# Moving the modulation sums of a transformer block to other stages, with x's tiles scaled on VectorE

### What is the reference?

```python
def first_block(x, c, positions, w_in, w_a, w_b, w_o, w_ada, b_ada, g_mix, g_ffn, ...):
    c_act = jax.nn.silu(c)
    for layer in range(DEPTH):
        mod = c_act @ w_ada[layer] + b_ada[layer]
        sh1, sc1, gt1, sh2, sc2, gt2 = jnp.split(mod[:, None, :], N_MOD, axis=-1)
        h = rmsnorm(x, g_mix[layer]) * (1 + sc1) + sh1
        x = x + (1 + gt1) * mixer(h, positions, w_in[layer], w_a[layer], w_b[layer], w_o[layer])
        h = rmsnorm(x, g_ffn[layer]) * (1 + sc2) + sh2
        x = x + (1 + gt2) * conv_ffn(h, w_up[layer], conv_w[layer], conv_b[layer], w_down[layer])
    return rmsnorm(x, g_final)
```

### Which lines change?

POOL's multiplication of x's tiles by the inverse root goes; VectorE does it, one tile per weight row, after the first of that row's two sums. The first row's weights are rounded before the root; its second sum is taken ahead of its tile. The sixteen scale biases become one VectorE instruction, and ScalarE's copies of c go to row 2. Of the 192 late sums, "sb" takes 64 instead of 48, the indexer none instead of 12, "dsa" 32 instead of 36, "merge" 64 instead of 96, and "wo" 32 instead of none, through a ring of their own; the totals of the last third of the rows are made after "wo".

```diff
             square_tiles(T, range(KD), lambda k: x1[:, k, :])
+            round_unit("ga", 0, 0)
             norm_root(act, T)
-            act.wait_ge(c_ready, 1)
-            for n in range(2):
-                nc.scalar.activation(c_chunk[n], c_all[:, n * LATE:(n + 1) * LATE], ACT.Copy).then_inc(c_ready, 1)
             act.wait_ge(params_in, 16)
+            act.wait_ge(rms_ready, 1)
...
-            for k in range(KD):
-                last = nc.scalar.activation(mod[:, 2, k:k + 1], param("b_ada", KD + k), ACT.Identity, scale=param("g_mix", k),
-                                            bias=param("g_mix", k))
-            step(last)
             modulation(0)
             for k in range(KD):
-                round_unit("ga", k, 0)
+                if k:
+                    round_unit("ga", k, 0)
+                if k == 2:
+                    act.wait_ge(c_ready, 1)
+                    for n in range(2):
+                        nc.scalar.activation(c_chunk[n], c_all[:, n * LATE:(n + 1) * LATE], ACT.Copy).then_inc(c_ready, 1)
                 act.wait_ge(h_scaled, k + 1)
...
+            def scale_tile(k):
+
+                nc.vector.tensor_tensor(hT[:, k, 0:T], x1[:, k, :], rms[:, 0:T], ALU.mult).then_inc(h_scaled, 1)
             ada_sum(0)
             ada_sum(1)
+            dve.wait_ge(params_in, 16)
+            nc.vector.scalar_tensor_tensor(mod[:, 2, :], param("b_ada", KD, 2 * KD), 1.0, param("g_mix"), ALU.add, ALU.mult)
             for k in range(KD):
                 if k + 1 < KD:
                     ada_sum(2 * k + 2)
+                if k:
+                    scale_tile(k)
                 rest_unit("ga", k, 0)
                 if k == 0:
                     norms["dve"] += 1
                     dve.wait_ge(rooted, norms["dve"])
                     nc.vector.reciprocal(rms[:, 0:T], rms[:, 0:T]).then_inc(rms_ready, 1)
+                    ada_sum(3)
+                    dve.wait_ge(rms_ready, 1)
+                    scale_tile(0)
                 dve.wait_ge(h_hi, k + 1)
                 nc.vector.tensor_tensor(hlo[:, k, 0:T], hT[:, k, 0:T], hhi[:, k, 0:T].bitcast(F32), ALU.subtract).then_inc(h_lo, 1)
-                if k + 1 < KD:
+                if 0 < k < KD - 1:
                     ada_sum(2 * k + 3)
...
-                late(0, i, 0, 3)
+                late_sb(i, last, 0, 4)
                 rest_unit("sb", 4, i)
...
-                late(1, 0, 3 * s + 3, 3 * s + 6)
...
-                late_merge(i, 0, 6 if last else 3)
+                late_merge(i, 0, 4 if last else 2)
...
-            by_rows_dve("wo", lambda u, i: [tile(mergedT, i * 4 + u)])
+            by_rows_dve("wo", lambda u, i: [tile(mergedT, i * 4 + u)], beside=late_wo)
             add_gated("wo", mod[:, 2, :])
             rest_half("up", 1, 0, 0)
+            dve.wait_ge(late_used, 4 * LATE_ROWS)
+            late_total(2 * KD, LATE_ROWS)
...
-            pool.wait_ge(rms_ready, 1)
-            for k in range(KD):
-                nc.gpsimd.tensor_tensor(hT[:, k, 0:T], x1[:, k, :], rms[:, 0:T], ALU.mult).then_inc(h_scaled, 1)
             pool.wait_ge(phase_done, 3 * 2)
...
-            for c in range(2):
-                repeat(pool, 4, lambda i: late_loads(i * LATE_I + c * LATE_ROWS, LATE_I, lambda j: (i * LATE_I + (2 * KD + j), c),
-                                                     first(i) and c == 0))
-            repeat(pool, 8, lambda i: late_loads(i * LATE_I + 2 * LATE_ROWS, LATE_I,
-                                                 lambda j: (i * (LATE_I // 2) + (2 * KD + j // 2), 2 + j % 2)))
+            repeat(pool, 3, lambda i: late_loads(i * KD, KD, lambda j: (i * KD + (2 * KD + j), 0), first(i)))
+            late_loads(3 * KD, KD, lambda j: (2 * KD + j, 1))
+            late_loads(4 * KD, 2 * KD, lambda j: (3 * KD + j, 1))
+            repeat(pool, 8, lambda i: late_loads(i * 8 + LATE_MERGE, 8, lambda j: (i * 4 + (2 * KD + j // 2), 2 + j % 2)))
+            pool.wait_ge(merged, KD)
+            repeat(pool, 4, lambda i: late_loads(i * 8 + LATE_WO, 8, lambda j: (i * 4 + (4 * KD + j // 2), 2 + j % 2), ring_=wo_ring))
```

More of the change, by code:

```diff
@@ L35 @@
 LATE_ROWS = 3 * KD
-LATE_I = LATE_ROWS // 4
+LATE_MERGE = 4 * 16 + 2 * 16
+LATE_WO = LATE_MERGE + 8 * 8
 SBUF_START = 16512
@@ L512, in ada_tile @@
             return work[:, u % ADA_SLOTS * D:(u % ADA_SLOTS + 1) * D]
+        wo_ring = work[:, 0:NSLOT * LATE].rearrange("p (a n) -> p a n", a=NSLOT)
         past, seen = const("past"), const("seen")
@@ L1797, in merge @@
                 if last:
-                    act.wait_ge(late_used, 4 * LATE_ROWS)
+                    act.wait_ge(late_used, LATE_WO)
                     for u in range(2):
@@ L2199, in _, with late_sum @@
             dve.wait_ge(c_ready, 3)
-            def late_sum(before, j, c, cs, at):
+            def late_sum(before, j, c, cs, at, ring_=late_ring):
                 n = j % NSLOT
@@ L2205, in late_sum, with late, late_sb, late_dsa @@
                 to = late_sums[:, c, at:at + 1] if isinstance(at, int) else late_sums[:, c, bass.ds(at, 1)]
-                nc.vector.scalar_tensor_tensor(late_ring[:, n, :], late_ring[:, n, :], 1.0, cs, ALU.mult, ALU.mult,
+                nc.vector.scalar_tensor_tensor(ring_[:, n, :], ring_[:, n, :], 1.0, cs, ALU.mult, ALU.mult,
                                                accum_out=to).then_inc(late_used, 1)
-            def late(c, i, j0, j1):
+            def late(c, before, row, j0, j1):
                 for j in range(j0, j1):
-                    late_sum(i * LATE_I + c * LATE_ROWS, j, c, c_chunk[c], i * LATE_I + j)
+                    late_sum(before, j, c, c_chunk[c], row + j)
+            def late_sb(i, last, j0, j1):
+                late(1 if last else 0, i * KD, 0 if last else i * KD, j0, j1)
+            def late_dsa(i, j0, j1):
+                late(1, 4 * KD + 12 * (i - 1), KD + 12 * (i - 1), j0, min(j1, LATE_MERGE - 4 * KD - 12 * (i - 1)))
             def late_merge(i, j0, j1):
                 for j in range(j0, j1):
-                    late_sum(i * LATE_I + 2 * LATE_ROWS, j, 2 + j % 2, c_late[2 + j % 2],
-                             i * (LATE_I // 2) + j // 2)
+                    late_sum(i * 8 + LATE_MERGE, j, 2 + j % 2, c_late[2 + j % 2], i * 4 + j // 2)
+            def late_wo(i, j0, j1):
+                for j in range(j0, j1):
+                    late_sum(i * 8 + LATE_WO, j, 2 + j % 2, c_late[2 + j % 2], i * 4 + (j // 2 + 2 * KD), wo_ring)
             def late_up(row, c):
@@ L2257, in sb @@
                     turn(2)
-                late(0, i, 3, 6)
+                late_sb(i, last, 4, 8)
                 rest_unit("sb", 5, i)
@@ L2263, in sb @@
                     turn(3)
-                late(0, i, 6, 9)
+                late_sb(i, last, 8, 12)
                 ahead(rest_unit, "sb", i, last)
-                late(0, i, 9, LATE_I)
+                late_sb(i, last, 12, KD)
             rotated(dve, 4, sb)
@@ L2283, in _ @@
             sb_masked(4)
-            late(1, 0, 0, 3)
             dve.wait_ge(sines, 4)
@@ L2396, in dsa @@
                     rest_unit("dsa", 2, i)
-                late(1, i, 0, 3)
+                late_dsa(i, 0, 3)
                 rest_unit("dsa", 3, i)
@@ L2403, in dsa @@
                 dsa_probs(i)
-                late(1, i, 3, 6)
+                late_dsa(i, 3, 6)
                 rest_unit("dsa", 5, i)
@@ L2407, in dsa @@
                 rope(kT[:].rearrange("p a t -> p (a t)"), bank[:, 1, :], 2 * T, tabs128, 64, k2_read, i + 1)
-                late(1, i, 6, 9)
+                late_dsa(i, 6, 9)
                 ahead(rest_unit, "dsa", i, last)
-                late(1, i, 9, LATE_I)
+                late_dsa(i, 9, 12)
                 if split:
@@ L2414, in _ @@
             step.settle()
-            with dve.Fori(2, 3) as i:
-                dsa(i, False)
+            dsa(2, False)
             dsa(3, True)
@@ L2440, in merge @@
                     y_rest(1)
-                late_merge(i, 6 if last else 3, 12 if last else 6)
+                late_merge(i, 4 if last else 2, 8 if last else 4)
                 dve.wait_ge(gates_landed, 16 if first(i) else 32)
@@ L2451, in merge @@
                 else:
-                    late_merge(i, 6, 9)
+                    late_merge(i, 4, 6)
                 multiplied(dve, "merge", 3, i)
@@ L2462, in merge @@
                 if not last:
-                    late_merge(i, 9, 12)
+                    late_merge(i, 6, 8)
             rotated(dve, 8, merge)
-            dve.wait_ge(late_used, 4 * LATE_ROWS)
+            dve.wait_ge(late_used, LATE_WO)
             def late_total(lo, hi):
@@ L2474, in late_total, with by_rows_dve @@
                 step(nc.vector.tensor_tensor(total, total, param("b_ada", 2 * KD + lo, 2 * KD + hi), ALU.add))
-            late_total(0, LATE_ROWS)
-            nc.vector.scalar_tensor_tensor(gain[:, 1, :], mod[:, 4, :], 1.0, param("g_ffn"), ALU.add, ALU.mult)
+            late_total(0, 2 * KD)
```

(27 more changed lines are left out.)

### What did one profiled run look like?

One profiled execution on the slowest core, in us unless ns is written; L12 is line 12 of the kernel. 1 busy time (PEld: TensorE's weight loads), 2 busy tenths in 40 slices (PEclk: granted clock), 3 DMA queues, 4 the chain that ended last, 5 costly groups with the idle time before them and its releaser, 6 DMA issues.

```text
span 3009.1 us, 61354 instructions
## 1 busy us (share of the span) xinstructions
PE 2887.4 (96%) x24492; PEld 2743.2 (91%) x24492; DVE 2006.1 (67%) x3123; ACT 1359.6 (45%) x1942; POOL 196.7 (7%) x306
## 2 busy tenths in 40 slices
PE   4899999998999999999999999989999999999997
PEld 4899989998988888889999999888989999999997
DVE  6976898786577777784446557664666666665445
ACT  4455444533455555554445444223455444444443
POOL 3011101221000000010000000021000000000000
PEclk8999999999999999999999999999999999999999
DMA  8997657997556666675554554210445555555552
GB/s 326 404 303 233 224 173 254 311 319 252 192 174 223 210 203 219 214 239 194 183 181 140 178 168 151 88 46 17 159 136 182 181 181 184 186 186 180 185 181 98
DMA packets 393928, 591.18 MB, mean 196 GB/s; under 512 B 20480, under 2 KB 352384, under 8 KB 373824
## 3 DMA queue, kind: packets, MB, share of 16 engines
q1 hardware_dynamic: 370528, 517.28, 51.3%
q0 software_dynamic: 20480, 67.13, 6.4%
q10 hardware_dynamic: 2784, 4.85, 0.4%
HBM read 585.01 MB, written 4.19 MB: 196 GB/s over the span
## 4 chain that ended last, share of the span: by engine, by line
PE 83%; DVE 8%; DMA 5%; ACT 2%; issue 1%; DVEq 0%; ACTq 0%; SPq 0%; POOLq 0%; POOL 0%
PE bank L469 17%; PE bank L470 17%; PE bank L471 17%; PE bank L476 16%; PE bank L477 8%; PE bank L1241 4%; DMA late_ring<-w_ada_turned_dram 3%; DVE wlo L403 2%; DVE work L2175 2%; DMA work<-w_ada_turned_dram 1%; PE bank L789 1%; DVE late_ring L2206 1%; ACT whi L392 1%; PE bank L1122 0%; DMA res<-xT_dram 0%
## 5 line engine op out<-in xcount | busy, mean ns | idle before, releaser
L403 DVE TENSOR_TENSOR wlo<-ring,whi 128x1024 fp32r<-128x1024 f32 x908 | 1088.3, 1223 | 480.4 <-ACT whi L392 478.2
L392 ACT ACTIVATE whi<-ring 128x1024 fp32r<-128x1024 f32 x908 | 938.5, 1052 | 792.0 <-PE bank L471 488.9
L469 PE MATMUL bank<-hx,whi 128*128 128x256 f32 (+4 forms) x2720 | 782.4, 288 | 47.6 <-DVE hx L2188 34.8
L470 PE MATMUL bank<-hx,whi 128*128 128x256 f32 (+4 forms) x2720 | 772.8, 284 | 0.0
L471 PE MATMUL bank<-hx,wlo 128*128 128x256 f32 (+4 forms) x2720 | 772.6, 284 | 0.0
L476 PE MATMUL bank<-hx,whi 128*128 128x512 f32 x2112 | 742.6, 395 | 2.4 <-DVE wlo L403 1.8
L477 PE MATMUL bank<-hx,wlo 128*128 128x256 f32 x2112 | 592.3, 280 | 0.0
L469 PEld LDWEIGHTS bank<-hx,whi 128*128 128x128 f32 (+1 forms) x2720 | 514.6, 189 | 63.9 <-DVE wlo L403 32.9
L469 PE MATMUL bank<-xs,whi 128*128 128x256 f32 (+1 forms) x1920 | 541.5, 282 | 7.4 <-DVE xs L462 6.1
L470 PE MATMUL bank<-xs,whi 128*128 128x256 f32 (+1 forms) x1920 | 541.9, 282 | 0.0
L471 PE MATMUL bank<-xs,wlo 128*128 128x256 f32 (+1 forms) x1920 | 541.6, 282 | 0.0
(11 more groups left out here) (337 smaller groups left out, 2624.4 us busy)
## 6 DMA issues: line engine op xcount, KB each, us to landing
ring<-w_in_dram SPq DMA_DIRECT2D x136, 1024.0 KB, 5.5
ring<-w_up_dram SPq DMA_DIRECT2D x88, 1024.0 KB, 5.1
ring<-w_down_dram SPq DMA_DIRECT2D x88, 1024.0 KB, 4.8
ring<-w_gate_up_dram SPq DMA_DIRECT2D x88, 1024.0 KB, 5.0
late_ring<-w_ada_turned_dram POOLq DMA_DIRECT2D x256, 256.0 KB, 4.5
work<-w_ada_turned_dram SPq DMA_DIRECT2D x32, 1024.0 KB, 10.3
ring<-w_oab_dram SPq DMA_DIRECT2D x32, 1024.0 KB, 6.1
ring<-w_out_dram SPq DMA_DIRECT2D x16, 1024.0 KB, 5.2
```

Of the source, the lines that this page charges most:

```text
L392: nc.scalar.activation(half_of(whi, u, h, n), ring[:, u % PLAN[phase][3], h * n // 2:(h + 1) * n // 2], ACT.Copy)\
L403: nc.vector.tensor_tensor(half_of(wlo, u, h, n), ring[:, u % PLAN[phase][3], h * n // 2:(h + 1) * n // 2], half_of(whi, u, h, n).bitcast(F ...
L469: nc.tensor.matmul(out_ap, a[0], b[0], start=start, stop=False, **kw)
L470: nc.tensor.matmul(out_ap, a[0], b[1], start=False, stop=False, **kw)
```

### How fast was the old version?

| | |
|---|---|
| time, median of 3 runs | 3010.37 us (3010.16 to 3014.16) |
| the profiled execution | 3010.79 us, span 3009.1 us |
| TensorE matmul busy | 2887.4 us (96%) |
| VectorE busy | 2006.1 us (67%) |
| ScalarE busy | 1359.6 us (45%) |
| POOL busy | 196.7 us (7%) |
| TensorE waiting for VectorE's low part of x in "ga" (L2188) | 34.8 us in 15 waits, the longest 14.3 us |
| TensorE waiting for the first squares (L767) | 20.1 us |
| TensorE waiting for the low parts of weights (L403) | 11.8 us in 8 waits |

### What was predicted before the run?

The prediction took TensorE to wait for VectorE once per weight row in the first 156 us, and later stages to be TensorE's. About 12 us from the first stage plus 1 us from late sums gave 2997 us, between 2989 and 3004.

### Faster or slower?

The edit saved 1.0% of the run time.

The kernel took 2980.86 us (median of 4 runs, 2978.88 to 2985.97) against 3010.26 us (median of 4, 3009.37 to 3014.16) for the kernel before on the same chip: a ratio of 0.9899 (95% interval 0.9887 to 0.9911), 29.4 us by the medians. The forecast was 2997 us with a range from 2989 to 3004, so the gain was more than twice the 13 us expected.

What follows compares the result with a forecast made beforehand.

Steps and rivals of the forecast that it cites:

- The first stage was said to end about 12 us earlier: First stage: about 14 us gained, less 2 us possibly taken back by the load queue; the shift reaches the kernel's end.
- TensorE was to start about 7.5 us sooner: Start of first stage: copies, tiny operations and first rounding (9.6 us) leave the path; one sum (about 2.3 us) precedes the tile.
- VectorE's sums were to shed what POOL's work cost them: First stage's row cycle: 9.70 us while POOL multiplies, 7.03 us once POOL is done, as POOL's work slows VectorE's.
- four row cycles slowed by POOL: First stage: four slow cycles lose about 2.4 us each, 9.5 us together, which the change would recover.
- the steps: First stage: earlier start, faster row cycles and the sum taken ahead, less fifteen multiplications (5.1 us), together about 14 us.
- The 2 us that the loads were then to take back: Late in the first stage: the load queue, 0.93 busy, may take back 2 us of the gain.
- the term for the late sums: Stages behind the first: added sums find room in attention and output projection; moving late sums counts as 1 us of gain.
- what the merge and the indexer were to give, 2 us: Indexer and merge: taking late sums out may give 2 us, and new stalls may cost as much.
- The strongest way to a slower kernel: Attention loop and output projection: 16 and 32 added sums all on TensorE's path cost about 29 us, ending near 3027 us.

### Why was the prediction wrong in size?

**The main cause of the measured gain** is that the merge no longer waits for the loads of its late sums; the prediction did not look for these waits. They account for 17 to 18 of the 29.4 us, and the first stage for 12.4. In the kernel before, the merge took twelve late sums per pass through a ring of four slots, whose loads landed after a median of 5.1 us. VectorE's program has these sums ahead of the low parts of the weights and of x, so when a load was late (27 waits, 39.3 us) the low parts came late, and TensorE waited for them. In the last pass the twelve sums took 19.9 us. TensorE waited there 4.1 us for a weight's low part and 6.1 us for the first x parts of the output projection, and its granted clock averaged 0.87 over those 40 us, against 1.00 in the kernel after. Moving 32 of the 96 sums into the output projection, with a ring of their own, cut the merge and the head of the output projection from 205 to 189 us. With those 32 sums put back into the merge and all else as changed, the kernel took 3001.5 us against 3012.8 us for the kernel before: 18 of the 29.4 us were gone.

**The first stage was said to end about 12 us earlier; it did, in part by luck.** With its part of the change alone the kernel took 2998.9 us against 3011.3 us, 12.4 us less. TensorE was to start about 7.5 us sooner: the low part of x's first tile starts at 33.20 us instead of 41.10, 7.9 us sooner. VectorE's sums were to shed what POOL's work cost them: a sum of 128x2048 took 2.81 us beside POOL and takes 2.29 us now, and a row cycle 7.37 us instead of 9.70. But the prediction counted four row cycles slowed by POOL, 9.5 us lost, and the kernel before has three (from 41.10 to 50.43, 60.13 and 69.30 us, that is 9.33, 9.70 and 9.17 us against 7.03), 7.1 us lost. With three, the steps add up to 11.8 us instead of 14. The 2 us that the loads were then to take back were given without a row for their size, and they happen to make up for the miscount. The low part of x's last tile came 13.5 us earlier (142.15 against 155.62), and the merge started 12 us earlier. The loads also hold the stage for longer than was said: the DMA engines are 0.97 busy from 33.9 to 150.2 us in the kernel after.

The Trainium skill, page "SBUF — State Buffer", section "Who interferes with whom", says that a VectorE instruction with two SBUF inputs contends with a GpSimd instruction that reads SBUF. The trace agrees in direction: 2.81 us a sum while POOL multiplied, 0.52 us more than without it.

**The step that failed is the term for the late sums: "I count 1 us of gain", on the ground that "later stages are TensorE's".** It measured 17.0 us on top of the new first stage (29.4 us for the whole change less 12.4 us for the first stage), and 11.6 us with the old one (2999.7 against 3011.3 us). Within it, what the merge and the indexer were to give, 2 us, was the term put far too low. The attention stage, with TensorE busy for 280.16 of 285 us, was taken for all stages behind the first. It was right for attention, which is unchanged with four more sums per pass (280.05 of 285 us), and for the output projection, where TensorE stays busy for all of 85 us with the 32 sums beside it. It was wrong for the merge. There the busy shares also look like TensorE's, 162.00 of 165 us, but late loads make up half of the chain of waits (49.6% from 545 to 745 us, against 3.6% in the kernel after), and the next stage waited for the last of them.

**Loads or VectorE's time?** Halving the bytes of the merge's loads, with VectorE's work unchanged, gave 9.6 us and took the late loads out of the chain (4.5%). Cutting the sums from 691 to 224 ns, with the loads unchanged, gave 7.6 us and left them in it (40.8%), and two thirds of the freed VectorE time became waits for loads. So the loads weigh more, but neither is the whole: a slot's round consists of the load, the wait for VectorE to come to it, and the sum, and twelve sums per pass kept four slots turning with little to spare. Eight per pass leave room: VectorE's waits for late loads in the merge fell to 3.6 us, although a load then took longer to land (a median of 6.0 us). The last pass now has two bursts of four sums, as many as there are slots.

**How much is the last pass?** From the last matmul of the attention, early in the merge's first pass, to the first one of the output projection, the same 1440 matmuls took 188.1 us in the kernel before, 178.2 us with half the bytes and 172.7 us in the kernel after, in one profiled execution each. Half the bytes removed all waits for the weights' low parts and left the 6.1 us wait for the output projection's x parts. By these executions that last wait is about a third of what the late sums cost in the merge.

**What stays open.** Four sums less in the last pass alone gave 7.2 us (2.7 to 11.1), too wide to check this third. The two parts of the change gave 12.4 and 11.6 us by themselves and 29.4 together; the 5.4 us between are within the intervals and not explained. Whether the x parts of the output projection came late because they share the ring's memory, or because VectorE's program has the sums ahead of them, was not separated: no run gave them a memory of their own, or the merge more slots.

**The strongest way to a slower kernel did not come about:** neither the sums added to attention (2298 matmuls in 285 us, 2301 before) nor those added to the output projection (719 in 85 us, 724 before) lengthened their stages noticeably.

### What carries over to other kernels?

Work that is slipped into spare time of another engine needs more than busy time: count how many rounds its buffer slots must turn in a pass, with the landing time from the trace, and what has to wait for the last of them. A burst of more sums than the ring has slots waits for landings in its midst: here up to 4.23 us ahead of the fifth sum. A stage with TensorE busy for 98% can still be paced by something else and end in a stall at its border, so follow the chain of waits through each stage that a change takes work out of or puts it into, not only through the stage that it is written for. When a buffer shares memory with the next stage's input, or an engine's program has the one's last work ahead of the other's input, the last load of the one can hold the start of the other.

### What did the runs show of the hardware?

A late load of 256 KB took 3.1 to 7.9 us from issue to landing in the merge of the kernel before, with the DMA engines 0.92 busy; half the bytes brought the median only from 5.1 to 4.1 us. The Trainium skill, page "DMA: Bandwidth & Descriptors", section "Anatomy of one DMA — SWDGE (gpsimd) path", gives a fixed part of about 2.0 us plus the bytes at 436 GB/s; an estimate by it is 2.6 us for 256 KB and 2.3 us for half. The shortest loads come near it (3.1 and 2.5 us), and the medians beside the weight loads are about twice that, so the measured ones decide here.

A stall cost more than its idle time. After TensorE's wait of 6.1 us the granted clock was 0.50, the level of 1.2 GHz, and 17 matmuls took 3.6 us; before the stalls, at 1.00 (2.4 GHz), 44 took 5.0 us (kernel before, columns as in the rows of stretches above: stretch, length, busy us and counts of PE, PEld, DVE, ACT, POOL, then granted clock, DMA share, GB/s):

```profile
715.00:720.00 5.00, 5.00 (x44) 5.00 (x43) 1.88 (x5) 1.60 (x3) 1.35 (x3) 1.00 0.96 283
...
738.40:742.00 3.60, 3.58 (x17) 3.58 (x18) 3.60 (x7) 0.07 (x1) 0.00 (x0) 0.50 0.73 248
```

In the kernel after, with 0.7 us of waiting, the clock of that part stayed at 1.00. Over the merge and the output projection the same 2289 matmuls kept TensorE busy for 276.9 us before and 272.4 us after: 4.5 of the 16 us were slower matmuls, beside 11.5 us of idle time.
